# Triangular inverses by 32x32 blocks, and a group's loads spread over the stages, in a two-block network kernel

**Trace summary.** One profiled execution on the slowest core, in us unless ns is written; L12 is line 12 of the kernel. 1 busy time (PEld: TensorE's weight loads), 2 busy tenths in 40 slices (PEclk: granted clock), 3 DMA queues, 4 the chain that ended last, 5 costly groups with the idle time before them and its releaser, 6 DMA issues.

```text
span 2530.2 us, 39164 instructions
## 1 busy us (share of the span) xinstructions
PE 2463.5 (97%) x16044; PEld 2053.2 (81%) x16044; DVE 1483.7 (59%) x1961; ACT 1244.0 (49%) x1658; POOL 188.2 (7%) x219
## 2 busy tenths in 40 slices
PE   8999999999999999999999999999999999998898
PEld 7886888888888888887888888878788888788786
DVE  5457544584656666666444545445767554587666
ACT  5446444474555555555444444534445455455442
POOL 3002000000000000000000100000000001144330
PEclk9999999999999999999999999999999999899999
DMA  8756666655655555556555655545466676313352
GB/s 266 243 167 134 210 204 203 199 187 187 212 169 197 194 183 179 173 199 232 195 188 199 195 197 181 164 138 169 167 231 221 212 239 240 93 49 71 104 184 101
DMA packets 236298, 460.35 MB, mean 182 GB/s; under 512 B 9824, under 2 KB 30009, under 8 KB 234496
## 3 DMA queue, kind: packets, MB, share of 16 engines
q1 hardware_dynamic: 217008, 419.54, 50.4%
q0 software_dynamic: 18576, 38.28, 5.5%
q10 hardware_dynamic: 576, 0.53, 0.1%
HBM read 443.58 MB, written 14.74 MB: 181 GB/s over the span
## 4 chain that ended last, share of the span: by engine, by line
PE 47%; DVE 4%; ACT 2%; issue 1%; DVEq 0%; ACTq 0%
PE bank L418 12%; PE bank L420 12%; PE bank L419 12%; PE bank L2410 2%; DVE d_products L2367 1%; PE bank L2480 1%; PE bank L2238 1%; PE bank L2838 1%; PE bank L2507 0%; PE bank L463 0%; PE bank L465 0%; PE bank L464 0%; ACT w_high L268 0%; PE bank L2557 0%; PE bank L2563 0%
## 5 line engine op out<-in xcount | busy, mean ns | idle before, releaser
L274 DVE TENSOR_TENSOR w_low<-raw,w_high 128x1024 fp32r<-128x1024 f32 x768 | 927.6, 1220 | 787.3 <-ACT w_high L268 786.5
L268 ACT ACTIVATE w_high<-raw 128x1024 fp32r<-128x1024 f32 x768 | 804.6, 1057 | 911.9 <-PE bank L420 893.9
L418 PE MATMUL bank<-w_high,b_h_high 128*128 128x512 f32 x696 | 272.9, 392 | 0.0
L420 PE MATMUL bank<-w_high,b_h_low 128*128 128x512 f32 x696 | 271.1, 390 | 0.0
L419 PE MATMUL bank<-w_low,b_h_high 128*128 128x512 f32 x696 | 270.8, 389 | 0.0
L418 PE MATMUL bank<-w_high,a_h_high 128*128 128x512 f32 (+1 forms) x632 | 243.8, 386 | 0.0
L420 PE MATMUL bank<-w_high,a_h_low 128*128 128x512 f32 (+1 forms) x632 | 242.8, 384 | 0.0
L419 PE MATMUL bank<-w_low,a_h_high 128*128 128x512 f32 (+1 forms) x632 | 242.7, 384 | 0.0
L418 PE MATMUL bank<-w_high,c_x_high 128*128 128x512 f32 x496 | 195.4, 394 | 0.0
L420 PE MATMUL bank<-w_high,c_x_low 128*128 128x512 f32 x496 | 193.2, 390 | 0.0
L419 PE MATMUL bank<-w_low,c_x_high 128*128 128x512 f32 x496 | 193.0, 389 | 0.0
(11 more groups left out here) (461 smaller groups left out, 3756.6 us busy)
## 6 DMA issues: line engine op xcount, KB each, us to landing
raw<-in_w_up SPq DMA_DIRECT2D x88, 1024.0 KB, 5.0
raw<-in_w_in SPq DMA_DIRECT2D x75, 1024.0 KB, 5.1
raw<-in_ev_w_in SPq DMA_DIRECT2D x48, 1024.0 KB, 5.1
raw<-in_w_down SPq DMA_DIRECT2D x44, 1024.0 KB, 5.0
raw<-in_w_out SPq DMA_DIRECT2D x16, 1024.0 KB, 5.0
raw<-in_ev_w_out SPq DMA_DIRECT2D x16, 1024.0 KB, 5.0
raw<-in_od_w_r SPq DMA_DIRECT2D x16, 1024.0 KB, 5.8
raw<-in_od_w_k SPq DMA_DIRECT2D x16, 1024.0 KB, 5.0
```

Source lines behind the costliest of these rows:

```text
L268: act.activation(wh[n % 4][:, :, 0:width], raw_half, ACT.Copy).then_inc(sem("w_high_made"), 1)
L274: vec.tensor_tensor(wl[n % 4][:, :, 0:width], raw_half, wh[n % 4][:, :, 0:width].bitcast(F32), ALU.subtract).then_inc(sem("w_low_made"), 1)
L418: pe.matmul(b, xh, wh[n][:, k % 2, 0:width], start=(c == 0 and k == 0), stop=False)
L420: mm = pe.matmul(b, xl, wh[n][:, k % 2, 0:width], start=False, stop=(c == j.chunks - 1 and k == 3))
```

**Timings so far.**

| what | value |
|---|---|
| time, median of 3 runs | 2526.94 us (2525.55 to 2529.38) |
| the profiled execution's own time | 2532.03 us |
| its span in the trace | 2530.2 us |
| TensorE busy | 2463.5 us (97%) |
| weight loads busy | 2053.2 us (81%) |
| VectorE busy | 1483.7 us (59%) |
| ScalarE busy | 1244.0 us (49%) |
| level matmuls, first to last start | 2180.3 to 2414.6 us |

**Task.**

```python
def step(state, inp):
    r_t, w_t, k_t, v_t, kk_t, a_t = inp
    sa = jnp.einsum('bhvk,bhk->bhv', state, -kk_t)
    state = (state * w_t[:, :, None, :]
             + sa[..., None] * (kk_t * a_t)[:, :, None, :]
             + v_t[..., None] * k_t[:, :, None, :])
    return state, jnp.einsum('bhvk,bhk->bhv', state, r_t)
...
_, out = lax.scan(step, state0, xs)
```

**Change tried.** Levels 1 to 4 join blocks of at most 32 rows, so their matmuls now take only the 32x32 blocks on the diagonal of each 64x64 matrix: four diagonal tiles of the array instead of two, 32 columns instead of 64, twice as many matmuls. The masked copies, the copies on ScalarE and the transposes of these levels handle 128 elements per partition instead of 256. Level 5 joins the two 32x32 blocks: its Y stage is 32x32 matmuls, its T stage 64x64 as before, and before it two masked copies put the blocks into a cleared 64x64 tile ("WIDE"). The loads of group n+2, which came in three bursts, are each put behind a stage of their own of group n.

```diff
+    def block_products(pe, n, k, stage, t):
+        for h in range(4):
+            for i in range(4):
+                s, own = slice(32 * i, 32 * i + 32), slice(32 * (i % 2), 32 * (i % 2) + 32)
+                if stage == "Y":
+                    left = MB[n % 2][t][s, h, own]
+                    right = XI[n % 2][t][s, h, own] if k == 1 else XI_BLOCKS[n % 2][t][s, h, :]
+                else:
+                    left = YI[k - 1][t][s, h, :]
+                    right = T0[t][s, h, own] if k == 1 else T_BLOCKS[0][t][s, h, :]
+                op = pe.matmul(PS[t][s, 32 * h:32 * h + 32], left, right, start=True, stop=True)
+        return op
...
     def level_pe(pe, n, k, stage):
...
-            for h in range(4):
-                for b in range(2):
-                    s = slice(64 * b, 64 * b + 64)
-                    if stage == "Y":
-                        left, right = MB[n % 2][t][s, h, 0:64], XI[n % 2][t][s, h, :]
-                    else:
-                        left, right = YI[k - 1][t][s, h, :], x[s, h, :]
-                    op = pe.matmul(PS[t][s, 64 * h:64 * h + 64], left, right, start=True, stop=True)
+            if k < 5:
+                op = block_products(pe, n, k, stage, t)
+            else:
+                for h in range(4):
+                    for b in range(2):
+                        if stage == "Y":
+                            upper, lower = slice(64 * b, 64 * b + 32), slice(64 * b + 32, 64 * b + 64)
+                            op = pe.matmul(PS[t][lower, 32 * h:32 * h + 32], MB[n % 2][t][upper, h, 32:64],
+                                           XI_BLOCKS[n % 2][t][upper, h, :], start=True, stop=True)
+                        else:
+                            s = slice(64 * b, 64 * b + 64)
+                            op = pe.matmul(PS[t][s, 64 * h:64 * h + 64], LAST_I[s, t, h, :], WIDE[s, t, h, :],
+                                           start=True, stop=True)
...
     def level_act(act, n, k, stage):
...
-                act.activation(XT[n % 2][t][:, :, :], level_bank(t), ACT.Copy).then_inc(sem("level_act"), 1)
+                out, src = (T_BLOCKS[0][t], block_bank(t)) if k < 5 else (XT[n % 2][t][:, :, :], level_bank(t))
+                act.activation(out, src, ACT.Copy).then_inc(sem("level_act"), 1)
...
     def level_vec(vec, n, k, stage):
+        if k == 5 and stage == "Y":
+            if n == 0:
+                vec.wait_ge(sem("steps_filled"), 5)
+            for t in range(2):
+                inc(vec.copy_predicated(WIDE[:, t, :, :].rearrange("p h (c s) -> p h c s", c=2),
+                                        own_blocks.rearrange("p (c s) -> p c s", c=2).unsqueeze(1)
+                                        .to_broadcast([128, 4, 2, 32]),
+                                        T_BLOCKS[0][t].unsqueeze(2).to_broadcast([128, 4, 2, 32])))
...
-                inc(vec.copy_predicated(YI[k - 1][t], bcast4(lev[:, k, :]), level_bank(t)))
+                inc(vec.copy_predicated(YI[k - 1][t] if k < 5 else LAST_I[:, t, :, 0:32], blocks4(lev[k - 1]),
+                                        block_bank(t)))
...
-                inc(vec.transpose(flat(XI[n % 2][t]), flat(XT[n % 2][t])))
+                inc(vec.transpose(flat(XI_BLOCKS[n % 2][t]), flat(T_BLOCKS[0][t])))
...
     def group_rows(sp, n):
...
+        def step(name):
+            if n >= 2:
+                await_step(sp, "level_pe", name, n - 2)
         if n >= 2:
             await_step(sp, "prep_pe", "lora", n - 2)
+            await_step(sp, "prep_vec", "bonus_sum", n - 2)
+        step("1Y1")
+        load_kept(1, "group")
+        step("1T1")
         for k, name in enumerate(("od_w2_2", "od_a2_2")):
             load(W2[n % 2][0:LORA, k, :], a[name][0][:, cols], "group")
             load(W2[n % 2][LORA:LORA + 1, k, :], rows_of(ROW_NAMES[k])[cols].unsqueeze(0), "group")
-        if n >= 2:
-            await_step(sp, "prep_vec", "bonus_sum", n - 2)
...
-        load_kept(1, "group")
+        step("2Y1")
         load_row(KK)
-        if n >= 2:
-            await_step(sp, "level_pe", "2Y1", n - 2)
+        step("2T1")
         load_kept(0, "group")
-        if n >= 2:
-            await_step(sp, "level_pe", "2T1", n - 2)
+        step("3Y1")
         load_row(KA)
+        step("3T1")
         load_row(RK)
         if n >= 3:
             await_step(sp, "post_pool", "out", n - 3)
+        step("4T1")
         load_kept(2, "values")
+        step("5Y1")
         for k, name in enumerate(ROW_NAMES[GNW:]):
             load(GN_ROWS[n % 3][:, k, :], rows_of(name)[cols].partition_broadcast(128), "values")
...
     def group_gate(sp, n):
+        if n >= 2:
+            await_step(sp, "level_pe", "5T1", n - 2)
```

More of the change, by code:

```diff
@@ L84, in constant_tables @@
     q, m = r[:, None] % 64, r[None, :64]
[L85 to L88, removed]
+    t["level0"] = ((m == q + 1) & (q % 2 == 0)).astype(np.float32)
+    for k in range(1, 5):
+        a, b = (r[:, None] % 32) >> k, r[None, :32] >> k
+        t[f"level{k}"] = ((a == b + 1) & (b % 2 == 0)).astype(np.float32)
+    t["level5"] = np.tile((q >= 32).astype(np.float32), (1, 32))
+    t["ident_rows"] = (r[:, None] % 32 == r[None, :32]).astype(np.float32)
+    t["own_blocks"] = (q // 32 == m // 32).astype(np.float32)
     t["ident_blocks"] = (q == m).astype(np.float32)
@@ L2050, in build @@
           for i in range(2)]
-    STEPS_I = at("d_steps", [128, 10, 4, 64], F32, PH + 96)
-    YI = [[STEPS_I[:, 2 * k + t, :, :] for t in range(2)] for k in range(5)]
+    XI_BLOCKS, T_BLOCKS = [[[xi[:, 0:2, :].rearrange("p a (b s) -> p (a b) s", b=2) for xi in pair] for pair in both_of]
+                           for both_of in (XI, [[at(f"d_turned_blocks{t}", [128, 2, 64], F32, PH + 104 + 0.5 * t)
+                                                 for t in range(2)]])]
+    STEPS_I = at("d_steps", [128, 8, 4, 32], F32, PH + 96)
+    YI = [[STEPS_I[:, 2 * k + t, :, :] for t in range(2)] for k in range(4)]
+    LAST_I = at("d_last_steps", [128, 2, 4, 64], F32, PH + 100)
+    WIDE = at("d_turned_wide", [128, 2, 4, 64], F32, PH + 102)
     T0 = [at(f"d_first{t}", [128, 4, 64], F32, (81, 86)[t])[:, :, :] for t in range(2)]
@@ L2065, in build @@
     P2 = at("d_p2", [128, 2, GW], F32, PH + 116)
-    D_TABLES = 9 * 64 + 128 + 6
+    D_TABLES = 10 * 64 + 6
     d_tables = at("d_tables", [128, D_TABLES], F32, PH + 74)
[L2068 to L2072, removed]
+    first_lev = d_tables[:, 0:64].bitcast(mybir.dt.int32)
+    lev = [d_tables[:, 64 + 32 * k:96 + 32 * k].bitcast(mybir.dt.int32) for k in range(5)]
+    ident_rows = d_tables[:, 224:256]
+    own_blocks = d_tables[:, 256:320].bitcast(mybir.dt.int32)
+    ident_b = d_tables[:, 320:384]
+    both = d_tables[:, 384:512]
+    centred = d_tables[:, 512:640]
+    spans = d_tables[:, 640:D_TABLES]
     DSM = at("d_small", [128, 3, 64], F32, PH + 76.78125)
@@ L2112, in build @@
         "level_vec": [
-            x for k in range(1, 6) for x in (f"{k}Y0", f"{k}Y1", *((f"{k}X0", f"{k}X1") if k < 5 else ()))],
+            *(f"{k}{x}" for k in range(1, 5) for x in ("Y0", "Y1", "X0", "X1")), "4W0", "4W1", "5Y0", "5Y1"],
         "state_pe": ["r0", "w", "xq", "s", "p1", "p2", "o0", "ru"],
@@ L2151, in load_kept, with load_row @@
             load(RKVG[n % 3][k][:, :, :], kept[n, :, k, :, :], what)
+        def load_row(k):
+            load(ROWS[n % 2][:, k - KK, :], rows_of(ROW_NAMES[k])[cols].partition_broadcast(128), "group")
+        def step(name):
+            if n >= 2:
+                await_step(sp, "level_pe", name, n - 2)
         if n >= 2:
             await_step(sp, "prep_pe", "lora", n - 2)
+            await_step(sp, "prep_vec", "bonus_sum", n - 2)
+        step("1Y1")
+        load_kept(1, "group")
+        step("1T1")
         for k, name in enumerate(("od_w2_2", "od_a2_2")):
@@ L2156, in group_rows @@
             load(W2[n % 2][LORA:LORA + 1, k, :], rows_of(ROW_NAMES[k])[cols].unsqueeze(0), "group")
-        if n >= 2:
-            await_step(sp, "prep_vec", "bonus_sum", n - 2)
-        def load_row(k):
-            load(ROWS[n % 2][:, k - KK, :], rows_of(ROW_NAMES[k])[cols].partition_broadcast(128), "group")
-        load_kept(1, "group")
+        step("2Y1")
         load_row(KK)
-        if n >= 2:
-            await_step(sp, "level_pe", "2Y1", n - 2)
+        step("2T1")
         load_kept(0, "group")
-        if n >= 2:
-            await_step(sp, "level_pe", "2T1", n - 2)
+        step("3Y1")
         load_row(KA)
+        step("3T1")
         load_row(RK)
@@ L2374, in bcast4, with blocks4, block_bank @@
         return m.unsqueeze(1).to_broadcast([128, 4, 64])
+    def blocks4(m):
+        return m.unsqueeze(1).to_broadcast([128, 4, 32])
     def level_bank(t):
         return PS[t][:, 0:256].rearrange("p (h s) -> p h s", h=4)
+    def block_bank(t):
+        return PS[t][:, 0:128].rearrange("p (h s) -> p h s", h=4)
     def fill(pe, count):
@@ L2395, in level_pe @@
         for t in range(2):
```

(39 more changed lines are left out.)

**Forecast.** TensorE's stream was taken to bound most of each odd-layer group, VectorE the last third. Stage savings and copies mostly in slack came to about 1.5 us on each of eight groups, 12 us: 2515 us, range 2500 to 2531.

**After the run.** Change in run time: +0.79%.

The changed kernel is slower: 2547.60 us median (2543.26 to 2549.43, 4 runs) against 2526.24 us before, a ratio of 1.0079 with a 95% interval of 1.0067 to 1.0091. The prediction was 2515 us, range 2500 to 2531.

What follows compares the result with a forecast made beforehand.

Steps and rivals of the forecast that it cites:

- A stage costs 1.0 us: Levels 1 to 4, 64 records of 32 columns: 1.0 us at 16 ns each, 0.5 us if the pace halves; before, 1.15 us.
- 0.2 us saved a stage: Matmul stages of levels 1 to 4 in the odd layer's groups: about 0.2 us less each, 1.6 us a group.
- level 5's smaller first stage: First matmul stage of level 5: 0.4 us saved.
- The copies shrink: VectorE and ScalarE operations, 256 to 128 elements: about 300 ns; 1.3 us a group net of two new copies, mostly in slack.
- The pauses in issue: TensorE pauses such as 1.49 us in groups of 28 to 31 us: spread loads shorten, added instructions feed them; counted as nothing.
- half as many again in the levels: The added instructions in the levels: half as many again, which have to be fetched too and feed the issue pauses.
- 1.5 us saved on each of eight groups: Odd layer's eight groups: about 1.5 us saved on each, giving 12 us and a kernel of 2515 us.
- The strongest way to the other side: Small matmuls bound by issue, say 20 ns a record: stage 1.3 us, kernel 2537 us; chance of slower 0.17.
- the rival: From the experiments: new places of the loads put them in the way; with old places pauses go, 2510 to 2525 us.

**Why the prediction was wrong.**

The main cause of the 21 us lost is instruction supply. Cut into 32x32 blocks, a group's levels have 512 TensorE instructions more. TensorE's instructions come in packets of 256, never less than 3.3 us apart, which is 12.9 ns an instruction at best, and TensorE can run through a packet faster than that. It ran dry in the middle of stages, for up to 4.9 us, and its idle time on "issue" (waits for no engine and no data) in the groups rose from 10.1 to 33.9 us. The matmuls' own time is not the cause: in the first group, at full clock, TensorE was busy for 24.37 us, less than the 25.35 us of an undisturbed group before, and the group was 2.7 us longer, with 3.2 us of such pauses in it. With the same tiles and columns, but half as many instructions in the block products, the kernel took 2522.16 us instead of 2547.60.

Point by point:

- *A stage costs 1.0 us if its matmul records keep a pace of 16 ns, 0.5 us if the time halves with the columns; 0.2 us saved a stage, and 0.4 us on level 5's smaller first stage, 2.0 us a group.* Too low: at full clock the 64 records took 0.75 us against 1.15 us for the 32 before, and the matmuls of all levels kept TensorE busy for 8.8 us in a group instead of 11.39. But a record comes with a weight load, and the sum looked at the pace of one stage, not at how long the supply lasts at such a pace. A stage of 64 records is 128 instructions; run in 0.75 us, that is half a packet in under a quarter of the time in which a packet comes.
- *The copies shrink from 438 and 427 ns to about 300.* Right: 295 and 297 ns, and the two new copies 442 ns each.
- *The pauses in issue: spreading the loads shortens some, the added instructions feed them; counted as nothing.* This is the step that failed. The two do not balance. The spread of the loads alone gave 2526.08 us, no change (ratio 1.0001, 0.9992 to 1.0011). The added instructions brought the "issue" waits from 10.1 to 33.9 us; taking as many away again made the kernel 25.4 us faster with whole loads and 24.7 us with small loads, which bring an eighth of the data from group 3 on. The trace of the kernel before had the signs: five pauses of 1 to 4 us in stages that waited for no engine, and the diff doubles the products. The prediction also took the added instructions too low, as half as many again in the levels: it was 256 matmul records on 320, four fifths, with as many weight loads.
- *1.5 us saved on each of eight groups, 12 us in all.* No group of the changed kernel showed it. If the 3.2 us of pauses in its first group cost their full length, that group would have taken 26.4 us without them, 0.5 us less than before (an estimate). With half the instructions, which shortens the stages further, an unpaused group lasted 25.56 us, against 26.91 before. Over the kernel that was worth 3.9 us with whole loads, and 6.6 us with small ones, when almost no pause was left. So even without the added instructions the 12 us were two to three times what came. In the kernel with small loads 5.6 us went where TensorE, behind waits for VectorE, ran at a granted clock of about half; the prediction had no term for the clock.
- *The strongest way to the other side: the stream is bound by issue at some 20 ns a record, and the kernel ends at 2537 us.* The side was right, the mechanism not: the records ran faster than 16 ns, and the stream stopped between them. Its sum has a slip, too: a stage of 1.3 us instead of 1.15, eight times, is 1.2 us a group and not 1.5; over eight groups the 1.2 give the 10 us of the 2537.

The loads were the rival. They do delay packets: in a pause of 4.92 us the DMA engines were 65% busy, and with the small loads the longest pauses in the block products fell from 4.9 to 1.7 us. But the old stages gained 7.5 us from small loads, too, against 11.0 for the new ones, which is the same within the noise, and with the loads back in their old places the blocks took 2551.82 us, no less than with the new ones.

A part of the loss is the granted clock, which fell to the level of 1.2 GHz around the long pauses: 0.51 in the 5.7 us behind one of them, where 16 small matmul records took 0.85 us instead of 0.47. Four such runs of 16 cost 1.5 us in that group. Over whole groups, TensorE was busy for 24.37 us at a clock of 1.00 and for 26.2 to 26.4 us in the three next ones at about 0.90, some 1.9 us more in each. How much that makes in the whole kernel wasn't separated from the pauses themselves.

**What to carry to other kernels.**

Cutting matmuls into more and smaller tiles saved array time here and multiplied instructions. Before doing so in an unrolled stretch, divide its time by its instructions and compare that with the instruction queue's packets in the profile. Here 12.9 ns an instruction was the best that the supply gave, weight loads counted; an undisturbed group before, 1432 instructions in 26.91 us, needed one every 18.8 ns, and a changed one without its pauses, 1944 in 26.4 us, would need one every 13.6 ns. "Issue" pauses in the middle of a stage whose data are ready were the sign: the kernel before had five, and each was TensorE out of instructions. With twice the columns for the same stationary block, and half the instructions, the changed kernel was 25.4 us faster. When an experiment removes a suspected contention, run the same removal on the old kernel as well: small loads helped the changed kernel by 11.0 us, which looked like contention of its own until the old one gained 7.5 from them, the same within the noise.

**What the runs showed of the hardware.**

- TensorE's instructions come in packets of 16 KB, 256 instructions, on a DMA queue of their own, 3.3 us apart at the least, and 3.35 us where the DMA engines moved only 14 GB/s. At its stops TensorE goes on 1.2 to 1.5 us after a packet lands, and the next packet starts 1.1 us after that or later: it seems to be asked for only when TensorE begins on the last one.
- Matmul records of 32 columns on four diagonal tiles, with a weight load for each, ran at under 12 ns each at full clock (64 in 0.75 us), and at 16 ns where the granted clock was about half (64 in 1.00 us). The Trainium skill, "TensorE: Matmul & The Clock Gate", section "Wait — 56ns, not 53.3ns?", says that matmuls never start less than about 25 ns apart however few columns they have; on four tiles the trace shows less.
- The granted clock was at half in 5.7 us right behind a pause of 4.9 us in which TensorE did nothing.
